# A two-block transformer kernel: reordered engine queues, a 16-token chunk padded to 128 rows, and gates formed from tanh

## What was changed

In the second block: the gates use tanh with half the bias, since sigmoid(x) = (1 + tanh(x/2)) / 2; the "1 +" goes into the multiplication and the last 1/2 into the copy and subtraction that form the merged input. In NA the exponentials of the first tile are placed ahead of the copy of V's second half, and the high copy of the previous pair's output behind the first transposed copy. In MLA the splits and the output step of a head change places with the gate and the row maximum, reciprocals are taken of one column and then spread by a copy, and at the start of MLA the rotation of q comes ahead of two weight splits; TensorE gets one wait more there. In the first block the 16-row chunk is handled as 128 rows, with zeros in V (differential attention) or in the scores (retention) beyond row 16. The diff, with the repeated parts cut:

```diff
-        def meta_pT(t, n):
...
-            a = P if t == 4 else 512 + P * t
-            return A[1][0:META, a:a + n]
+        def diff_pT_at(t, c):
...
+            a = P if (t, c) == (4, 0) else 512 + P * (c - t // 4)
+            return A[1][:, a:a + P]
...
-                    pe.matmul(A[c % 2][0:n, 0:w], rk[:, q0:q0 + n], rq[:, SEQ - w:SEQ],
+                    pe.matmul(A[c % 2][:, 0:w], rk[:, q0:q0 + P], rq[:, SEQ - w:SEQ],
...
-                        dst = A[1][0:n, half * P:half * P + P] if t == 0 else A[0][:, a:a + P]
-                        last = tr(dst, rvT[half][:, q0:q0 + n])
+                        dst = A[1][:, half * P:half * P + P] if t == 0 else A[0][:, a:a + P]
+                        last = tr(dst, rvT[half][:, q0:q0 + P])
...
-                        k0, kn = TILES[c]
+                        k0 = TILES[c][0]
...
-                        last = pe.matmul(dst, rST[0:kn, a:a + n], rV[0:kn, c, :], start=(c == t), stop=(c == 0))
+                        last = pe.matmul(dst, rST[:, a:a + n], rV[:, c, :], start=(c == t), stop=(c == 0))
...
-                    for c in range(t, 0, -1):
-                        tr(A[1][:, 512 + P * (c - 1):512 + P * (c - 1) + n],
-                           p[0:n, TILES[c][0]:TILES[c][0] + P], n)
-                    tr(meta_pT(t, n), p[0:n, 0:META], n).then_inc(d_tr, 1)
+                    for c in range(t, -1, -1):
+                        last = tr(diff_pT_at(t, c), p[0:n, TILES[c][0]:TILES[c][0] + P], n)
+                    last.then_inc(d_tr, 1)
...
                 def pv(t):
...
-                        kn = TILES[c][1]
-                        last = pe.matmul(A[1][0:n, 256:384], dT[t % 2][0:kn, c, 0:n], dV[0:kn, c, :],
+                        last = pe.matmul(A[1][0:n, 256:384], dT[t % 2][:, c, 0:n], dV[:, c, :],
...
+            pe.wait_ge(evicted[Count(U_MLA + 1).slot], val(Count(U_MLA + 1).turns() + 2))
             with pe.Fori(0, 3) as i:
...
-                act.activation(rV[0:META, 0, :], A[1][0:META, 0:RET_DV], ACT.Copy).then_inc(r_v, 1)
+                act.activation(rV[:, 0, :], A[1][:, 0:RET_DV], ACT.Copy).then_inc(r_v, 1)
...
+            act.activation(dV[:, 0, :], ident, ACT.Copy, scale=0.0)
+            act.drain()
...
             def diff_project(u, k, e):
...
-                    act.activation(dT[t % 2][0:META, 0, 0:n], meta_pT(t, n), ACT.Copy)
-                    act.activation(dT[t % 2][:, 1:t + 1, :],
-                                   A[1][:, 512:512 + P * t].rearrange("p (c n) -> p c n", n=P),
+                    c0 = t // 4
+                    if c0:
+                        act.activation(dT[t % 2][:, 0, :], diff_pT_at(t, 0), ACT.Copy)
+                    act.activation(dT[t % 2][:, c0:t + 1, :],
+                                   A[1][:, 512:512 + P * (t + 1 - c0)].rearrange("p (c n) -> p c n", n=P),
...
                 def out_o(t):
...
-                for half, (c, n) in enumerate(((0, 5), (5, 4))):
+                def copy_v(half):
+                    c, n = ((0, 5), (5, 4))[half]
...
-                if 2 * i + p:
-                    na_high(2 * i + p - 1)
...
+                copy_v(0)
...
+                    if t == 0:
+                        copy_v(1)
...
+                    if t == 0 and 2 * i + p:
+                        na_high(2 * i + p - 1)
...
+                if isinstance(i, int):
+                    split(una + 2, kg)
+                else:
+                    split_turned(una + 2, kg)
+                act.wait_ge(k_pv, val(turn(i, 1 + e, 2)))
+                r, s = 64 * e, 64 * (1 - e)
+                act.activation(mx[r:r + VD, :], MLA_OT[s:s + VD, :], ACT.Copy).then_inc(k_oc, 1)
...
-                act.activation(sgn[:, :], acc(G[una.slot], GS), ACT.Sigmoid,
+                act.activation(sgn[:, :], acc(G[una.slot], GS), ACT.Tanh, scale=0.5,
...
-                act.wait_ge(k_pv, val(turn(i, 1 + e, 2)))
-                r, s = 64 * e, 64 * (1 - e)
-                act.activation(mx[r:r + VD, :], MLA_OT[s:s + VD, :], ACT.Copy).then_inc(k_oc, 1)
-                if isinstance(i, int):
-                    split(una + 2, kg)
-                else:
-                    split_turned(una + 2, kg)
...
             def mla_merge(u, n, kc):
...
-                act.activation(sgl[:, :], acc(G[u.slot], GS), ACT.Sigmoid,
+                act.activation(sgl[:, :], acc(G[u.slot], GS), ACT.Tanh, scale=0.5,
...
-                act.activation(MH2[:, bass.ds(n, 1), :], tm2[0][:, 0:SEQ].unsqueeze(1), ACT.Copy).then_inc(mg_hi, 1)
+                act.activation(MH2[:, bass.ds(n, 1), :], tm2[0][:, 0:SEQ].unsqueeze(1), ACT.Copy, scale=0.5).then_inc(mg_hi, 1)
...
             with act.Fori(0, KC - 1) as n:
...
-            dve.tensor_copy(col_b[:, :], G[0][:, 512:584])
+            dve.tensor_copy(col_b[:, 0:48], G[0][:, 512:560])
+            dve.tensor_scalar(col_b[:, 48:64], G[0][:, 560:576], 0.5, None, ALU.mult)
+            dve.tensor_copy(col_b[:, 64:72], G[0][:, 576:584])
...
+            dve.memset(rST[:, 0:ST_W[0]], 0.0)
+            dve.drain()
...
             with dve.Fori(0, RET_H) as h:
...
-                    rec = dve.reciprocal(nrc[:, t, :].rearrange("p (e n) -> p e n", e=2),
-                                         nst[:, 6, :].unsqueeze(2).to_broadcast([P, 2, NA_HD]))
+                    dve.reciprocal(nst[:, 7, :], nst[:, 6, :])
...
+                def spread(t):
+                    dve.drain()
+                    rec = dve.tensor_copy(nrc[:, t, :].rearrange("p (e n) -> p e n", e=2),
+                                          nst[:, 7, :].unsqueeze(2).to_broadcast([P, 2, NA_HD]))
...
-                if c:
-                    na_low(c - 1)
...
+                    spread(t)
+                    if t == 0 and c:
+                        na_low(c - 1)
...
-            split(Count(U_LORA + 10))
...
+            split(Count(U_LORA + 10))
...
-            for k in range(2):
-                dve.tensor_copy(mks[k][R, :], mkr[R, :])
+            dve.tensor_copy(mks[0][R, :], mkr[R, :])
...
             def mla_turn(u, parity):
...
-                    rec = dve.reciprocal(mrc[:, t, :], mst[:, t % 2, 2:3].to_broadcast([P, P]))
+                    dve.reciprocal(mst[:, t % 2, 3:4], mst[:, t % 2, 2:3])
+                    dve.drain()
+                    rec = dve.tensor_copy(mrc[:, t, :], mst[:, t % 2, 3:4].to_broadcast([P, P]))
...
+                mla_out(i, e)
...
-                dve.tensor_tensor(NG[0][:, c, 0:h], G[s][:, 0:h].unsqueeze(1), sgn[:, 0:h].unsqueeze(1), ALU.mult)
-                dve.tensor_tensor(NG[1][:, c, 0:h], G[s][:, h:SEQ].unsqueeze(1), sgn[:, h:SEQ].unsqueeze(1),
-                                  ALU.mult).then_inc(evicted[s], 1)
+                dve.scalar_tensor_tensor(out=NG[0][:, c, 0:h], in0=sgn[:, 0:h].unsqueeze(1), scalar=1.0,
+                                         in1=G[s][:, 0:h].unsqueeze(1), op0=ALU.add, op1=ALU.mult)
+                dve.scalar_tensor_tensor(out=NG[1][:, c, 0:h], in0=sgn[:, h:SEQ].unsqueeze(1), scalar=1.0,
+                                         in1=G[s][:, h:SEQ].unsqueeze(1), op0=ALU.add,
+                                         op1=ALU.mult).then_inc(evicted[s], 1)
...
-                mla_out(i, e)
-                if more:
...
-            split_turned(Count(U_MLA + 2), 6)
-            split(Count(U_MLA + 3), 2)
...
+            split_turned(Count(U_MLA + 2), 6)
...
+            split(Count(U_MLA + 3), 2)
+            dve.tensor_copy(mks[1][R, :], mkr[R, :])
...
             with dve.Fori(0, 3) as i:
...
-                dve.tensor_tensor(tm2[1][:, 0:SEQ], acc(G[s], GS), sgl[:, :], ALU.mult).then_inc(evicted[s], 1)
+                dve.scalar_tensor_tensor(out=tm2[1][:, 0:SEQ], in0=sgl[:, :], scalar=1.0, in1=acc(G[s], GS),
+                                         op0=ALU.add, op1=ALU.mult).then_inc(evicted[s], 1)
...
-                dve.tensor_tensor(ML2[:, c, :], tm2[0][:, 0:SEQ].unsqueeze(1), MH2[:, c, :].bitcast(F32),
-                                  ALU.subtract).then_inc(m_lo, 1)
+                dve.scalar_tensor_tensor(out=ML2[:, c, :], in0=tm2[0][:, 0:SEQ].unsqueeze(1), scalar=0.5,
+                                         in1=MH2[:, c, :].bitcast(F32), op0=ALU.mult,
+                                         op1=ALU.subtract).then_inc(m_lo, 1)
...
             with dve.Fori(0, KC - 1) as n:
...
```

## What the kernel has to compute

```python
# first block
ret  = retention(rq, rk, rv)                    # keys: 16 meta + 512
diff = diff_attention(dq, dk, dv, lam, ...)     # keys: 16 meta + 512
# second block
g = jax.nn.sigmoid(gates + b_gate)
s = einsum('bqhd,bkhd->bhqk', q * q.shape[-1] ** -0.5, k)
p = softmax(s);  o = einsum('bhqk,bkhd->bqhd', p, v)
y = g_na * (o_na @ w_o_na) + g_mla * (o_mla @ w_o_mla)
out = y @ w_out
```

## Where the time went without the edit

| what | value |
|---|---|
| profiled execution, time | 2919.91 us |
| its span | 2918.1 us |
| TensorE busy | 2828.7 us (97%) |
| VectorE, ScalarE busy | 1520.5 us (52%), 1168.5 us (40%) |
| mean granted TensorE clock | 0.982 of full |
| granted clock in 2100 to 2160 us (start of MLA) / 2160 to 2220 us | 0.94 / 1.00 |
| ScalarE copy of the second half of V in NA | 4 x 599 ns |
| ScalarE copy `na_oT_hi` <- `na_out` in NA | 4 x 620 ns |
| ScalarE table load at the gate and at the exponential of a head of MLA | 8 and 8 x 1283 ns |
| VectorE reciprocal of a 128x128 broadcast, MLA | 32 x 942 ns |

### One profiled run, no edit

How to read it: one execution, slowest core, us unless ns; L and a number is a source line. 1 busy time by engine, 2 the same in 40 slices (tenths; PEclk the granted TensorE clock), 3 DMA queues, 4 the chain that set the end, 5 groups by cost and what they waited for, 6 DMA issues and landing times.

```text
span 2918.1 us, 42679 instructions
## 1 busy us (share of the span) xinstructions
PE 2828.7 (97%) x14934; PEld 2320.0 (80%) x14934; DVE 1520.5 (52%) x2307; ACT 1168.5 (40%) x1817; POOL 36.3 (1%) x28
## 2 busy tenths in 40 slices
PE   8999999999999999999999999999999999899998
PEld 6778878779987788879998878887777778788887
DVE  3325455555564666567754484465456554433334
ACT  4323455432222332246643242345655543432223
POOL 0000000000000000000000000000000000000000
PEclk9999999999999999999999999989999999899999
DMA  4224221243343455536653333331111123133332
GB/s 116 72 65 130 81 57 56 67 137 114 117 139 113 124 154 162 166 108 180 179 162 94 94 92 95 94 93 51 51 43 47 42 55 97 53 92 94 94 94 87
DMA packets 504140, 288.81 MB, mean 99 GB/s; under 512 B 17593, under 2 KB 483978, under 8 KB 503898
## 3 DMA queue, kind: packets, MB, share of 16 engines
q1 hardware_dynamic: 504026, 287.33, 33.5%
HBM read 285.20 MB, written 2.10 MB: 98 GB/s over the span
## 4 chain that ended last, share of the span: by engine, by line
PE 82%; issue 8%; DVE 4%; ACT 3%; ACTq 1%; DVEq 1%; DMA 0%; POOL 0%; POOLq 0%; SPq 0%
PE unit_acc L801 72%; PE aux L785 3%; PE aux L1348 1%; PE aux L1002 1%; DVE w_lo L2128 1%; PE aux L975 1%; ACT w_hi L1473 1%; PE aux L822 1%; PE unit_acc L1371 1%; PE aux L928 1%; PE aux L1233 1%; PE unit_acc L1253 1%; ACT mla_p L2021 0%; DVE mla_stat L2882 0%; ACTq L1477 0%
## 5 line engine op out<-in xcount | busy, mean ns | idle before, releaser
L801 PE MATMUL unit_acc<-h_hi,w_hi 128*128 128x512 f32 (+1 forms) x2376 | 829.2, 373 | 16.5 <-DVE h_lo L2197 8.6
L801 PE MATMUL unit_acc<-h_lo,w_hi 128*128 128x512 f32 (+1 forms) x2376 | 808.5, 365 | 0.0
L801 PE MATMUL unit_acc<-h_hi,w_lo 128*128 128x512 f32 (+1 forms) x2376 | 807.1, 364 | 0.0
L2128 DVE TENSOR_TENSOR w_lo<-raw,w_hi 128x1024 fp32r<-128x1024 f32 (+2 forms) x409 | 486.0, 1188 | 483.3 <-ACT w_hi L1473 474.7
L1473 ACT ACTIVATE w_hi<-raw 128x1024 fp32r<-128x1024 f32 (+2 forms) x409 | 422.3, 1033 | 673.0 <-PE unit_acc L801 631.1
L801 PEld LDWEIGHTS unit_acc<-h_hi,w_hi 128*128 128x128 f32 x2376 | 425.7, 189 | 115.3 <-issue 23.3
L801 PEld LDWEIGHTS unit_acc<-h_hi,w_lo 128*128 128x128 f32 x2376 | 426.2, 189 | 76.5
L801 PEld LDWEIGHTS unit_acc<-h_lo,w_hi 128*128 128x128 f32 x2376 | 427.2, 190 | 69.9
L801 PE MATMUL unit_acc<-branch_hi,w_hi 128*128 128x512 f32 x448 | 177.6, 397 | 0.2 <-DVE w_lo L2128 0.2
L801 PE MATMUL unit_acc<-branch_lo,w_hi 128*128 128x512 f32 x448 | 177.0, 395 | 0.0
L801 PE MATMUL unit_acc<-branch_hi,w_lo 128*128 128x512 f32 x448 | 176.9, 395 | 0.0
(11 more groups left out here) (380 smaller groups left out, 3593.9 us busy)
## 6 DMA issues: line engine op xcount, KB each, us to landing
raw<-in_ffn_w_dram SPq DMA_DIRECT2D x180, 512.0 KB, 3.8
raw<-in_w_in_dram SPq DMA_DIRECT2D x142, 512.0 KB, 3.9
ada_raw<-in_w_ada_dram SPq DMA_DIRECT2D x72, 512.0 KB, 4.6
raw<-in_w_up_dram SPq DMA_DIRECT2D x32, 512.0 KB, 4.1
raw<-in_w_down_dram SPq DMA_DIRECT2D x32, 512.0 KB, 3.7
raw<-in_w_branch_dram SPq DMA_DIRECT2D x24, 512.0 KB, 3.8
raw<-in_ffn_w_dram SPq DMA_DIRECT2D x24, 384.0 KB, 3.2
raw<-in_w_out_dram SPq DMA_DIRECT2D x16, 512.0 KB, 3.6
```

The lines of the kernel that those rows point to most:

```text
L801: last = pe.matmul(G[s][0:n, 512 * j:512 * j + m], w[:, k, 0:n], x[:, k, a:a + m], start=(k == 0 and i == 0), stop=(k == kc - 1 and i == 2))
L2128: dve.tensor_tensor(wl[s][:, 0:kc, :], raw[s][:, 0:kc, :], wh[s][:, 0:kc, :].bitcast(F32), ALU.subtract).then_inc(lo_split, 1)
```

## On the chip

Change in run time: -1.4%.

| | time, us (median) | lowest to highest |
|---|---|---|
| before | 2921.93 | 2916.78 to 2923.26 |
| after | 2881.69 | 2877.37 to 2882.71 |

The ratio is 0.9863, with a 95% interval of 0.9846 to 0.988: the change takes off 40 us. The profiled execution after took 2881.29 us, with a span of 2879.5 us. TensorE is still busy 97% of it.

What follows compares the result with a forecast made beforehand. The prediction took TensorE, busy 97% of the span, to bound the kernel. Its terms, 5.5 us (start of MLA), 4.5 (NA), 3 (16-row chunk) and 0.5 (gates, reciprocals), summed to 13.5 us: 2908 us, between 2901 and 2916.

Steps and rivals of the forecast that it cites:

- The chunk of 16 rows: First block: its products took 331 ns against 279 ns; 3.3 us in differential attention, about 0.6 us in retention, counted 3 us.
- The gates and orders in MLA's heads: MLA: 16 tanh-gate table loads of 1.28 us lie beside TensorE's waits; with the short reciprocals they save 0.5 us.
- NA's wait for the exponentials: NA: TensorE waits 8.7 us in four places for first exponentials; about 1.1 us of each goes, 4.5 us in all.
- Start of MLA: Rotating q first saves 3.0 us of TensorE's 5.00 us wait, and the clock 2.5 us, so 5.5 us.
- The clock term: MLA's start: score products after the wait took 2.92 us against 1.45 us at full clock; estimated gain 2.5 us.
- The way to the other side: MLA: output step ahead of the row maximum delays the exponential 2 us or more in eight heads, ending near 2925 us.

## Review

### Why the prediction was wrong

The prediction named 2908 us (2901 to 2916); the kernel took 2881.69 us. The direction and most of the places were right, but two terms of the sum were far too small. The main cause of the 40 us is the chunk of 16 rows: with it padded to 128 rows and nothing else changed, the kernel took 2901.55 us against 2921.25 us.

- **The chunk of 16 rows, counted at 3 us.** This is the step that failed. The prediction multiplied the difference of the mean lengths (331 against 279 ns) by the number of products, as if a 16-row product were slow by itself, and took 3 us where its own two parts, 3.3 and 0.6 us, add to 3.9 us; the 0.6 us for retention has no row behind it. What costs is the change between 16 and 128 rows. In a kernel with the same 16-row products, but half the changes in retention, the products with V there took 3.46 us less, 0.216 us for each change, and a 16-row instruction next to its like took the same 0.216 us from start to start as one of 128 rows. Retention has 32 such changes (padding took off 6.6 us, 0.21 us each), differential attention 64 (11.5 us, 0.18 us each: 10.3 us on the products with V and 1.2 us on the first transposes behind them). Together that is 18.1 us; longer waits gave 2.0 us back, and most of the remaining 2.6 us of the padded kernel's 18.7 us is less time on the low clock. The Trainium skill, TensorEngine Tiling (Array Packing), section Key Properties, says "Changing tiling mode (not just tile) drains the TensorE". The trace agrees as far as weight loading sat idle ahead of each change, 0.33 us in retention and mostly 0.12 us in differential attention; that a product of 16 rows among those of 128 is such a change of mode is not shown here. The trace of before held most of the size already: in differential attention the 64 short products were busy for 16.0 us, 0.25 us each, and the 160 long ones for 23.7 us, 0.148 us each, so 6.5 us and not 3.3 us, and the neighbours' share came on top.
- **The gates and orders in MLA's heads, counted at 0.5 us.** The prediction took the 6.5 us in which TensorE waits for MLA's exponentials as the fixed round of scores, maximum and exponential, with the table loads beside it. The stage gave 9.7 us. At each of six boundaries between two heads the chain ran from ScalarE's table load (1.28 us) and gate (0.69 us) through the weight split behind them in the queue to VectorE's row maximum, which started 2.76 us after the new head's scores; after the change it started 1.66 us after them. With the tanh gates alone six of the nine waits went (the kernel took 6.6 us less); with the sigmoid gates kept, the queues reordered and the reciprocals shortened they went too. These six gave 6.5 us. The rest is at the last head: TensorE's wait there was 2.63 us before and with the tanh gates alone, 2.21 us with the new orders and 0.92 us with both, and the products behind it ran on the full clock (granted 1.00) and not partly on the low one (0.83). The Trainium skill, ScalarE: Activation LUTs, section "Table sets: the hidden batching unit", puts exp and tanh in one set and sigmoid in another; the trace agrees, as the 16 table loads at the gates and exponentials of MLA's heads became 3.
- **NA's wait for the exponentials, counted at 4.5 us:** the place was right and the size 6.8 us. The prediction took 1.1 us off each of the four waits, as ScalarE's exponentials pass two copies of some 0.6 us each. Three of the waits went whole (1.99 us each, 1.85 us in the steps), because ScalarE had also sat idle for 1.13 us ahead of V's second copy: the exponentials began 3.0 us after the start of the first copy and now begin 0.8 us after it, and the second copy, which TensorE still needs, ended as TensorE came to it. The first wait fell from 2.73 to 1.46 us. No kernel has NA's edits alone; but padding alone left the stage unchanged, so the 6.8 us belong to them.
- **Start of MLA, where the rotation of q comes first, counted at 5.5 us:** the stage gave 3.4 us. TensorE's wait fell by 3.1 us, as expected (3.0 us). The clock term of 2.5 us was mis-sized: it took the low clock to go with the long wait. After a wait of 1.89 us a part of the products still ran at 1.2 GHz (granted clock 0.83 over ten microseconds, against 0.66 before): the four score products took 1.0 us less, the unit products behind them 0.3 us more, and the weight split that was moved behind the rotation gave 0.4 us back.
- **The way to the other side,** that VectorE's output step, now ahead of the next head's row maximum, would hold it up by 2 us or more, didn't come: the step ends at 2155.85, the scores start at 2156.22, and the maximum starts at 2157.88, as soon as they are done.

The four terms (chunk, MLA's heads, NA, start of MLA) were 3, 0.5, 4.5 and 5.5 us; they came out as 19.0, 9.7, 6.8 and 3.4 us, which is the 38.7 us between the two traces within rounding. The first is the whole first block, its clock with it.

### What to carry to other kernels

Where a few products of 16 rows stand among those of 128, count the changes between the two, not the short products: pad them with zeros, or put them side by side (here in retention 3.46 us less, of which 0.8 us became a wait). In a pipelined engine read busy time over count, or start to start, not the mean length of one. And before a wait is called the fixed latency of a round, look when each engine in it was free: here VectorE was late for the maximum because it waited 3.33 us for a split that stood behind a table load in ScalarE's queue.

### What the runs showed of the hardware

- A change between 16 and 128 rows cost TensorE 0.18 to 0.22 us in the mean. In retention 0.09 us of it stand on the step before the change and 0.10 us on the step after it.
- Weight loading also sat idle around score products of 64 rows (0.36 us ahead of the first ones of NA and 0.33 us behind them), but for no more than 0.03 us at half of the changes from 96 to 128 rows.
- Removing work moved the low clock in places that the change doesn't touch. The mean granted clock was 0.982 before, 0.984 with the padded chunk alone, 0.985 after and 0.981 with tanh alone. In the trace of before 103 us ran at 1.2 GHz, and after 86 us. At half the rate 17 us less are worth at most some 8 us; this is an estimate, and it is a part of the stages' gains, not an addition to them.
- The length of a wait did not decide the clock behind it. The fourth pair of heads in NA had TensorE wait 1.99 us both before and in the kernel with half the changes of rows in retention; the four microseconds behind it had a granted clock of 1.00 before and 0.57 in the other. Why the wait of 1.89 us at the start of MLA was followed by a low clock and the 2.73 us in NA before was not stays open.
